# 18 of the 22 gate and up pairs of each FFN of a decoder layer, computed as seven block products of 256 columns

## What was changed

With the weights as blocks (gate or up by upper or lower half of the input channels) and h as blocks (half of the channels by half of the tokens), a pair of gate and up is a two by two block product. Tiles 4 to 21 of both FFNs now compute it as seven products of 512 channels by 256 tokens (Strassen's scheme in Winograd's form) in place of eight, each of 4 row blocks x 3 matmuls. Four sums of weight blocks are made for every pair (`sums`: `sa` holds two, `sb_f` two; two gate halves are first copied to banks, `stage`), rounded on ScalarE, their rest taken on GpSimd; the rest of the up chunk itself is taken on VectorE (`u_rest`). Four differences of h are made once in each FFN. Three partial results are copied out of the banks on ScalarE (`keep`) and added on VectorE (`combine`). `act` is held in fp32 (`act_f`) and split chunk by chunk in the down stage, through two buffers. The load and the transposes of `p` move from the start of the kernel to the second FFN.

```diff
+            def fast_lo(n, c0):
+                with pool.Fori(2, QUADS) as quad:
+                    for p in range(2):
+                        f = quad * 2 + p
+                        m = f + n * FAST - PLAIN
+                        pool.wait_ge(g_hi, m + 1)
+                        pool.tensor_tensor(wx_lo[:, 2, g_cols(p)], raw[:, raw_g(c0, p), WH:],
+                                           f32(wx_hi[:, 2, g_cols(p)]), ALU.subtract)
+                        pool.wait_ge(sa_hi, m + 1)
+                        pool.tensor_tensor(lo_at(sa_slot(c0, p)), sa[:], f32(hi_at(sa_slot(c0, p))),
+                                           ALU.subtract).then_inc(w_ready, 1)
+                        pool.wait_ge(w_hi_done, f * 2 + c0 + 2)
+                        pool.wait_ge(u_ready, m + 1)
+                        pool.tensor_tensor(lo_at(sb_slot(c0, p)), sb_f, f32(hi_at(sb_slot(c0, p))),
+                                           ALU.subtract).then_inc(w_ready, 1)
...
+            def h_gained(n, d):
+                nc.scalar.activation(hf[d // HALF][:, d % HALF, :], x_t[:, d, :], ACT.Copy,
+                                     scale=gain[:, 2 * n * KD + d:2 * n * KD + d + 1]).then_inc(hf_made, 1)
+            def x_round(n, i):
+                act.wait_ge(x_diff, 4 * n + (2, 3, 4, 1)[i])
+                dst = h_hi[:, 0:HALF, TH:S] if i == 3 else xs_hi[:, i, :, :]
+                nc.scalar.activation(dst, (x3_f, x2_f, x4_f, x1_f)[i], ACT.Copy).then_inc(x_diff_hi, 1)
+            def stage(n, c0, q, p):
+                slot = raw_g(c0, p)
+                act.wait_ge(raw_loaded[slot], loads_of(slot, c0 + 2 * p, q))
+                for i in range(2):
+                    nc.scalar.activation(bank[4 * (1 - n) + i][:], raw[:, slot, i * WH:(i + 1) * WH], ACT.Copy)\
+                        .then_inc(staged, 1)
+            def g_round(n, c0, q, p):
+                f = q * 2 + p
+                if isinstance(q, int) and f == PLAIN:
+                    act.wait_ge(w_used, c0 + SLOTS + 1)
+                else:
+                    act.wait_ge(w_used, f * 2 + c0 - 2)
+                nc.scalar.activation(wx_hi[:, 2, g_cols(p)], raw[:, raw_g(c0, p), WH:], ACT.Copy).then_inc(g_hi, 1)
+            def sa_round(n, c0, q, p):
+                act.wait_ge(s_made, (q * 2 + p + n * FAST - PLAIN) * 4 + 2)
+                nc.scalar.activation(hi_at(sa_slot(c0, p)), sa[:], ACT.Copy).then_inc(sa_hi, 1)
+            def u_round(n, c0, q, p):
+                slot = raw_u(c0, p)
+                act.wait_ge(raw_loaded[slot], loads_of(slot, c0 + 2 * p + 1, q))
+                nc.scalar.activation(hi_at(u_slot(c0, p)), raw[:, slot, :], ACT.Copy).then_inc(u_hi, 1)
+            def sb_round(n, c0, q, p):
+                act.wait_ge(s_made, (q * 2 + p + n * FAST - PLAIN) * 4 + 4)
+                nc.scalar.activation(hi_at(sb_slot(c0, p)), sb_f, ACT.Copy).then_inc(w_hi_done, 2)
+            def keep(n, q, p, i):
+                act.wait_ge(part_done, (q * 2 + p + n * FAST - PLAIN) * 6 + i + 1)
+                src = bank[4 * n + 1] if i == 1 else bank[4 * n + 3 * p]
+                nc.scalar.activation((kept_1, kept_7, kept_61)[i], src[:, 0:TH], ACT.Copy).then_inc(kept, 1)
+            def act_split(n, c0, ch, par, q=0):
+                g = q * SLOTS + ch
+                act.wait_ge(w_used, g + c0 + GU - 1 if not isinstance(g, int) or g >= 2 else c0 + GU - 2)
+                half = 0 if ch < DH else DH
+                if not half:
+                    act.wait_ge(act_made, g * 2 + n * NF + 2)
+                nc.scalar.activation(wx_hi[:, par, :].rearrange("p (a c) -> p a c", a=2),
+                                     act_f[:, bass.ds((g - half) * 2, 2), :], ACT.Copy).then_inc(act_hi_done, 1)
...
+                def pair(q, p, following, staging):
+                    keep(n, q, p, 0)
+                    if following:
+                        g_round(n, c0, *following)
+                        sa_round(n, c0, *following)
+                    else:
+                        act_split(n, c0, 0, 0)
+                    keep(n, q, p, 1)
+                    keep(n, q, p, 2)
+                    if following:
+                        u_round(n, c0, *following)
+                        sb_round(n, c0, *following)
+                    else:
+                        act.wait_ge(w_used, c0 + GU - 2)
+                        split(c0 + GU)
+                        act_split(n, c0, 1, 1)
+                    if staging:
+                        stage(n, c0, q + 1, p)
+                    silu(n, q * 2 + p, neg_gate)
+                with act.Fori(2, QUADS - 1) as quad:
+                    pair(quad, 0, (quad, 1), True)
+                    pair(quad, 1, (quad + 1, 0), True)
+                pair(QUADS - 1, 0, (QUADS - 1, 1), False)
+                pair(QUADS - 1, 1, None, False)
...
+                def sums(q, p):
+                    f = q * 2 + p
+                    m = f + n * FAST - PLAIN
+                    g, u = raw[:, raw_g(c0, p), :], raw[:, raw_u(c0, p), :]
+                    st = [bank[4 * (1 - n) + i] for i in range(2)]
+                    dve.wait_ge(raw_loaded[raw_u(c0, p)], loads_of(raw_u(c0, p), c0 + 2 * p + 1, q))
+                    dve.wait_ge(w_ready, f * 2 + c0 - 1)
+                    dve.wait_ge(staged, m * 2 + 1)
+                    nc.vector.tensor_tensor(sa[:, WH:], u[:, 0:WH], st[0][:], ALU.add).then_inc(s_made, 1)
+                    nc.vector.tensor_tensor(sa[:, 0:WH], g[:, WH:], st[0][:], ALU.add).then_inc(s_made, 1)
+                    dve.wait_ge(w_ready, f * 2 + c0)
+                    dve.wait_ge(staged, m * 2 + 2)
+                    dve.wait_ge(s_made, m * 4 + 1)
+                    nc.vector.tensor_tensor(sb_f[:, 0:WH], sa[:, WH:], st[1][:], ALU.add).then_inc(s_made, 1)
+                    dve.wait_ge(s_made, m * 4 + 3)
+                    nc.vector.tensor_tensor(sb_f[:, WH:], sb_f[:, 0:WH], u[:, WH:], ALU.add).then_inc(s_made, 1)
+                def u_rest(q, p):
+                    dve.wait_ge(u_hi, q * 2 + p + n * FAST - PLAIN + 1)
+                    nc.vector.tensor_tensor(lo_at(u_slot(c0, p)), raw[:, raw_u(c0, p), :], f32(hi_at(u_slot(c0, p))),
+                                            ALU.subtract).then_inc(u_ready, 1)
+                def combine(q, p, i):
+                    m = q * 2 + p + n * FAST - PLAIN
+                    dst, src, old, have = ((up_1, bank[4 * n + 2], kept_1, 1),
+                                           (neg_gate[:, TH:S], bank[4 * n + 3 * p], kept_7, 2),
+                                           (neg_gate[:, 0:TH], bank[4 * n + 1], kept_61, 3))[i]
+                    dve.wait_ge(part_done, m * 6 + i + 4)
+                    dve.wait_ge(kept, m * 3 + have)
+                    nc.vector.tensor_tensor(dst, src[:, 0:TH], old, ALU.add).then_inc(c_made, 1)
+                def fast_gate(q, p):
+                    f = q * 2 + p
+                    dve.wait_ge(c_made, (f + n * FAST - PLAIN) * 3 + 3)
+                    nc.vector.tensor_tensor(neg_gate, neg_gate, bank[4 * (1 - n) + 3][:], ALU.mult)\
+                        .then_inc(gate_scaled, 1)
+                def fast_up(q, p):
+                    f = q * 2 + p
+                    dve.wait_ge(silu_done, f + n * NF + 1)
+                    nc.vector.tensor_tensor(act_f[:, f, 0:TH], up_1, neg_gate[:, 0:TH], ALU.mult)
+                    dve.wait_ge(w_used, f * 2 + c0 + 2)
+                    nc.vector.tensor_tensor(act_f[:, f, TH:S], bank[4 * n + 3 * p][:, 0:TH], neg_gate[:, TH:S],
+                                            ALU.mult).then_inc(act_made, 1)
+                def act_rest(ch, par, q=0):
+                    g = q * SLOTS + ch
+                    half = 0 if ch < DH else DH
+                    dve.wait_ge(act_hi_done, g + n * 2 * DH + 1)
+                    nc.vector.tensor_tensor(wx_lo[:, par, :].rearrange("p (a c) -> p a c", a=2),
+                                            act_f[:, bass.ds((g - half) * 2, 2), :],
+                                            f32(wx_hi[:, par, :]).rearrange("p (a c) -> p a c", a=2),
                                             ALU.subtract).then_inc(act_ready, 1)
...
+                dve.wait_ge(hf_made, KD * n + HALF)
+                nc.vector.tensor_tensor(x1_f, hf[0][:, :, 0:TH], hf[0][:, :, TH:S], ALU.subtract).then_inc(x_diff, 1)
+                plain_up(1)
+                dve.wait_ge(hf_made, KD * n + KD)
+                nc.vector.tensor_tensor(x3_f, hf[1][:, :, TH:S], hf[0][:, :, TH:S], ALU.subtract).then_inc(x_diff, 1)
+                dve.wait_ge(x_diff, 4 * n + 1)
+                nc.vector.scalar_tensor_tensor(x2_f, x1_f, -1.0, hf[1][:, :, TH:S], ALU.mult, ALU.subtract)\
+                    .then_inc(x_diff, 1)
+                dve.wait_ge(x_diff, 4 * n + 3)
+                nc.vector.scalar_tensor_tensor(x4_f, x2_f, -1.0, hf[1][:, :, 0:TH], ALU.mult, ALU.subtract)\
+                    .then_inc(x_diff, 1)
```

(229 more changed lines are left out.)

70 lines of the change are left out of this document (37 added, 33 removed).

## The program it belongs to

```python
D_MODEL, SEQ, D_FF = 1024, 512, 2816

def swiglu(h, w_gate, w_up, w_down):
    return (jax.nn.silu(h @ w_gate) * (h @ w_up)) @ w_down

h = rms_norm(x, ffn1_norm)
x = x + 0.5 * swiglu(h, ffn1_w_gate, ffn1_w_up, ffn1_w_down)
...
h = rms_norm(x, ffn2_norm)
x = x + 0.5 * swiglu(h, ffn2_w_gate, ffn2_w_up, ffn2_w_down)
```

## Baseline

| | before |
|---|---|
| time, median of 3 | 924.93 us (924.88 to 925.01) |
| profiled execution's own span | 923.8 us |
| granted TensorE clock, mean | 1.000 |
| chain of waits, share of the span | TensorE 98%, VectorE 1% |
| TensorE busy | 918.1 us (99%), 4166 matmuls |
| TensorE weight loads | 758.7 us (82%), 188 ns each, beside the matmuls |
| VectorE busy | 300.1 us (32%) |
| ScalarE busy | 337.4 us (37%) |
| GpSimd busy | 408.1 us (44%) |
| VectorE, product of a bank and a tile, 512 columns | 692 ns |
| ScalarE, Silu of 512 columns | 613 ns |
| matmul record of 512 columns | 389 to 391 ns |

### Profiler output for the unedited kernel

How to read it: one execution, slowest core, us unless ns; L and a number is a source line. 1 busy time by engine, 2 the same in 40 slices (tenths; PEclk the granted TensorE clock), 3 DMA queues, 4 the chain that set the end, 5 groups by cost and what they waited for, 6 DMA issues and landing times.

```text
span 923.8 us, 11585 instructions
## 1 busy us (share of the span) xinstructions
PE 918.1 (99%) x4166; PEld 758.7 (82%) x4166; DVE 300.1 (32%) x479; ACT 337.4 (37%) x499; POOL 408.1 (44%) x192
## 2 busy tenths in 40 slices
PE   9999999999999999999999999999999999999998
PEld 8888888888888888887788888888888888888887
DVE  7522121111200501778958621112222200400552
ACT  5633232223321411568844632233322321321451
POOL 0544444444444444256665444444444444444430
PEclk9999999999999999999999999999999999999999
DMA  7633333333223243221224243333333323232211
GB/s 213 176 114 91 94 110 91 91 93 109 93 92 92 90 114 92 69 71 55 70 70 115 75 129 91 91 101 104 91 91 99 105 92 91 95 111 91 92 66 49
DMA packets 131044, 89.28 MB, mean 97 GB/s; under 512 B 11552, under 2 KB 116296, under 8 KB 131016
## 3 DMA queue, kind: packets, MB, share of 16 engines
q1 hardware_dynamic: 131000, 88.90, 32.7%
q10 hardware_dynamic: 16, 0.00, 0.0%
HBM read 86.80 MB, written 2.10 MB: 96 GB/s over the span
## 4 chain that ended last, share of the span: by engine, by line
PE 98%; DVE 1%; ACT 0%; issue 0%; DVEq 0%
PE bank L1282 32%; PE bank L1283 31%; PE bank L1284 31%; PE bank L1297 1%; PE bank L1507 1%; PE bank L1370 0%; DVE pr_lo L1093 0%; PE bank L1406 0%; ACT probs L623 0%; DVE d_lo L1054 0%; DVE probs L1086 0%; DVE probs L1071 0%; PE bank L1462 0%; PE bank L1463 0%; ACT w_hi L450 0%
## 5 line engine op out<-in xcount | busy, mean ns | idle before, releaser
L350 POOL TENSOR_TENSOR w_lo<-raw,w_hi 128x1024 fp32r<-128x1024 f32 x157 | 382.0, 2435 | 473.2 <-ACT w_hi L450 250.0
L1282 PE MATMUL bank<-h_hi,w_hi 128*128 128x512 f32 x844 | 329.9, 391 | 0.0
L1284 PE MATMUL bank<-h_hi,w_lo 128*128 128x512 f32 x844 | 328.6, 389 | 0.0
L1283 PE MATMUL bank<-h_lo,w_hi 128*128 128x512 f32 x844 | 328.5, 389 | 0.0
L1282 PEld LDWEIGHTS bank<-h_hi,w_hi 128*128 128x128 f32 x844 | 158.4, 188 | 33.9 <-issue 0.3
L1284 PEld LDWEIGHTS bank<-h_hi,w_lo 128*128 128x128 f32 x844 | 158.4, 188 | 32.9
L1283 PEld LDWEIGHTS bank<-h_lo,w_hi 128*128 128x128 f32 x844 | 158.5, 188 | 32.5
L508 ACT ACTIVATE w_hi<-raw 128x1024 fp32r<-128x1024 f32 x80 | 84.6, 1060 | 243.3 <-PE bank L1284 243.3
L450 ACT ACTIVATE w_hi<-raw 128x1024 fp32r<-128x1024 f32 x77 | 81.4, 1059 | 221.4 <-PE bank L1284 221.4
L1282 PE MATMUL bank<-act_hi,w_hi 128*128 (+1 forms) x352 | 136.9, 389 | 0.0
L1283 PE MATMUL bank<-act_lo,w_hi 128*128 (+1 forms) x352 | 136.9, 389 | 0.0
(11 more groups left out here) (181 smaller groups left out, 593.8 us busy)
## 6 DMA issues: line engine op xcount, KB each, us to landing
raw<-in_ffn_w_down SPq DMA_DIRECT2D x44, 512.0 KB, 3.7
raw<-in_ffn_w_gate SPq DMA_DIRECT2D x42, 512.0 KB, 3.9
raw<-in_ffn_w_up SPq DMA_DIRECT2D x42, 512.0 KB, 3.9
raw<-in_w_ple_gate SPq DMA_DIRECT2D x8, 512.0 KB, 3.7
raw<-in_w_in SPq DMA_DIRECT2D x6, 512.0 KB, 4.0
raw<-in_w_in SPq DMA_DIRECT2D x8, 256.0 KB, 3.6
raw<-in_w_out SPq DMA_DIRECT2D x4, 512.0 KB, 3.5
raw<-in_w_out SPq DMA_DIRECT2D x8, 256.0 KB, 4.2
```

The costliest lines, as they stand in the source:

```text
L350: pool.tensor_tensor(w_lo[:, slot, :], raw[:, slot, :], f32(w_hi[:, slot, :]), ALU.subtract).then_inc(w_ready, 1)
L1282: nc.tensor.matmul(dst, a_hi, b_hi, start=first, stop=False)
L1283: nc.tensor.matmul(dst, a_hi, b_lo, start=False, stop=False)
L1284: return nc.tensor.matmul(dst, a_lo, b_hi, start=False, stop=last)
```

## Timing with the edit

The edit saved 1.3% of the run time.

The changed kernel takes 912.88 us (median of 4 runs, 912.31 to 914.57) beside 924.90 us before (924.79 to 925.01) on the same chip: a ratio of 0.9872, with a 95% interval of 0.9858 to 0.9886. So it is faster by 12.0 us where 25 were forecast: 1.3%, clear of the noise, but within the 2% up to which a time is counted as the same, an outcome that the forecast gave a chance of 0.02. The profiled execution took 912.49 us, its span 910.7.

A forecast was written before the change was run, and what follows sets the result against it. The prediction took TensorE, through the interval between matmul starts, to bound the kernel. It summed 925 - 31 (36 pairs) + 8 (4 for pairs, 2 per FFN for seams) = 902 us, leaned to 900, range 894 to 914.

The forecast's parts named there:

- 0.85 us for a pair: Gate and up pairs: seven products at 10.0 us replace 10.88 us, saving about 0.85 us in each of 36, 31 us.
- The allowance of 0.1 us per pair: Gate and up pairs: 4 us added in all, as ScalarE, GpSimd and VectorE now have a deadline inside every pair.
- The strongest way to slower: Pairs: VectorE's round beside GpSimd reaches 11.5 us and replaces TensorE as pace; 36 x 0.6 added, 947 us; slower 0.06.
- the term for the seams: Start of the block products and turn between the down halves, where VectorE also splits act: 2 us per FFN added.
- took 2 us off with no row behind it: Whole kernel: from the sum of 902 us the forecast leaned to the lucky side, 900 us.
- a VectorE subtraction of 512 columns, 1.63 us: VectorE's work in the pairs: about 7 us at 1.2 us per 1024 columns, more beside GpSimd, where 512 took 1.63.

## Looking back

### Why the prediction was wrong in size, and right in what the block products save

The block products save nearly what was forecast. A matmul of 256 columns starts 0.120 us after the one before it through the whole stage, with a new weight load each time, so a pair takes 10.08 us for 10.88. The forecast had 0.119 and wrote 0.85 us for a pair; it is 0.80, and 28.8 us for 36 pairs in place of 31. This error is small.

The allowance of 0.1 us per pair, 4 us in all, for the deadlines of ScalarE, VectorE and GpSimd inside a pair was too much: in the middle of the stage no pair waits. The strongest way to slower, in which VectorE's round beside GpSimd becomes the pace of the pairs, didn't come about: it put the rest of the up chunk at 3.3 us, and in the steady pairs this takes 1.42. GpSimd waits there for VectorE's rest of the up chunk ahead of its last block, so most of the two fall apart.

The step that failed is the term for the seams, 2 us per FFN for the opening of the block products and the turn between the down halves. It was 7.8 us per FFN: 5.2 and 3.2 us at the openings, 2.6 and 4.5 at the turns, 15.6 us in all. That is the gap between the 28.8 us that the pairs give and the 13.1 us by which the span became shorter. With the measured terms the forecast's sum is 925 - 28.8 + 15.6 = 911.8. The forecast came to 902 and then took 2 us off with no row behind it. That 912.9 still lies inside its range of 894 to 914 is partly luck: the 4 us that the pairs didn't need made up for a part of the seams.

The forecast knew that VectorE is slow beside GpSimd, but not how. It read a VectorE subtraction of 512 columns, 1.63 us where 1024 take 1.22 alone, as a stretch to some double, and put it into the steady pairs, where the kernel avoids it. It left it out of the seams, where the new rests of `act` and the differences of h meet GpSimd's weight chunks. The 1.63 us was the mean of four unlike operations of the kernel before: 0.91, 2.35, 0.92 and 2.33 us. One of the long ones, on VectorE's timeline and on GpSimd's:

```profile
529.56 2.33 DVE L865 TENSOR_TENSOR act_lo<-tmp,act_hi 128x512 fp32r<-128x512 f32 x1 [0.81 <-ACT act_hi L498]
```

```profile
526.57 4.78 POOL L350 TENSOR_TENSOR w_lo<-raw,w_hi 128x1024 fp32r<-128x1024 f32 x2 [0.63 <-ACT w_hi L508]
```

It ended 0.54 us behind GpSimd's, whose end came 1.79 us after its start; in the short ones GpSimd's operation was over 0.36 us after the start. So the time isn't stretched by a factor: the operation waits for the end of GpSimd's.

The main cause of the shortfall is that standstill: a VectorE operation with both operands in SBUF doesn't advance while a GpSimd operation that began before it works. It is shown for the turns: with one GpSimd operation held back there in each FFN, and no work taken away, the kernel took 906.4 us in place of 912.9, and the rest of an `act` chunk took 1.23 us in place of 3.1 and 3.4. It is shown for the opening of FFN 1: without GpSimd's operations there the wait ahead of the first block pair fell from 3.0 to 0.5 us. And one order of the queues, run in one kernel without GpSimd in FFN 1 and with it in FFN 2, took 182.6 and 186.7 us for the same 18 pairs. The Trainium skill bears on this (SBUF — State Buffer, Who interferes with whom): a VectorE instruction with two SBUF inputs contends with a GpSimd instruction that reads SBUF, the pair of ports that they share is an exclusive lock, and issue order decides who blocks. The trace agrees: the rest of the up chunk in FFN 1 was issued 0.9 us after GpSimd's operation and ended 1.09 us behind it.

The second cause, smaller, is TensorE's clock. Behind the wait at the second turn the granted clock was 0.50 for some 3.4 us. In a run in which only the opening's order was changed the wait at this turn was the same, the clock stayed whole, and the down stage took 123.5 us in place of 125.1: 1.6 us. Behind the wait of 3.1 us at the opening of FFN 1 the half clock cost about 1.5 us of matmul time, but nothing in the end, by the comparison of two runs: without GpSimd there it was gone, and the first pairs waited as much longer, mostly for copies on ScalarE. What decides whether the clock falls behind such a wait wasn't tested; the four runs of the changed kernel had mean clocks of 0.994 to 0.998.

The third is the order of the queues at the opening, 1.6 us in FFN 1, visible only once GpSimd was out of the way: with GpSimd beside it the same order made the kernel 3.8 us slower.

Of the 15.6 us at the seams, the hold at the turns gave back 6.4 (1.6 of it the clock), GpSimd's absence at the opening of FFN 1 2.5, and the other order there 1.6. What stays open: the last 1.1 us of that opening, 0.8 us at the first turn, and the 3.2 us of FFN 2's opening. There the rest of the up chunk took 2.61 us ahead of the first pair, so it stood still too, but GpSimd's work was left out in FFN 1 alone.

### What to carry to other kernels

When a stage is made shorter by giving VectorE and GpSimd more to do, cost the seams between stages operation by operation, and not by the mean load: add GpSimd's time to that of every VectorE operation with two SBUF operands that can fall beside it. A hold on the engine that has slack (one wait ahead of one GpSimd operation in each FFN, 6.4 us here) may do more than reordering the engine that is late. Reordering that one without looking at its neighbour can cost time, as it did here.

### What the runs showed of the hardware

A matmul with a fresh 128x128 weight load each time starts 0.1200 us after the last at 256 columns and 0.2267 at 512, that is, the columns at 2.4 GHz and 13 ns more (256 / 2.4 = 106.7 ns, 512 / 2.4 = 213.3 ns), although the record of a weight load is 190 ns long: the records of loads overlap each other as well as the matmuls. At a granted clock of 0.50 the distance was 0.2134 us at 256 columns and 0.4267 at 512, the columns at 1.2 GHz with nothing added.

The standstill works both ways. Two VectorE operations of 1.2 us each took 6.7 us beside two of GpSimd, and the second of GpSimd's took 3.32 us in place of 2.40.

A TensorE wait of 3.0 us ahead of the block pairs was followed by half clock, one of 2.3 us at the first turn was not. The length of the wait alone doesn't settle it: the one of 2.6 us at the second turn was followed by 3.4 us of half clock in the changed kernel, and by none when only the opening's order was changed.
